# Root, sigmoid and SiLU leave ScalarE: powers on GpSimd and tanh in a hybrid decoder layer

## The chip, the cores and the metric

The kernel runs on the 8 cores of one Trainium2 chip. Each core takes one prompt sequence of 2048 tokens and 16 of the 128 decode rows, with all weights; the cores exchange nothing. The metric is the device time of the slowest core in microseconds. The profile shows one execution on that core, number 6.

## What is computed

Two layers, each of four parts, run over the prompt rows and the decode rows:

```python
def _rmsnorm(x, g):
    y = x * lax.rsqrt(jnp.mean(x * x, axis=-1, keepdims=True) + EPS)
    return y * g

h = _rmsnorm(x, g_mix)
proj = h @ w_in                      # u, v | xm | o_pre | ig, fg
u, v = split(gelu(z_gm)); v = _rmsnorm(v, gm_v_g)
y_gm = u * (tril(W_s) @ v + b)       # chunks of 128 positions
conv_act = silu(causal_conv(xm))     # depthwise, 4 taps
q, k = conv_act @ wq, conv_act @ wk * 128**-0.5;  v = xm @ wv
hc = _rmsnorm(mlstm(q, k, v, ig, log_sigmoid(fg)))   # per head of 128
y_ml = sigmoid(o_pre) * (hc + ml_skip * conv_act)
x = x + concat(y_gm, y_ml) @ w_out
x = x + cross_attention(_rmsnorm(x, g_xa), memory)   # softmax over 256 tokens
x = x + square(relu(_rmsnorm(x, g_ffn) @ w_up)) @ w_down
```

## The kernel before

Every operation is recorded by a helper (`MM`, `TR`, `ACT`, `VE`, `DMA`, lines 215 to 228) in a list per engine, with the tiles that it reads and writes. `flush` emits each list in the order in which it was recorded, with semaphore waits in front of an operation for the last writer and the readers of its tiles, on its own engine too except on PE. So each engine works through its list in program order, and an operation that waits holds everything behind it. In the profile one line stands for a helper: L216 matmul, L219 transpose, L222 ACT, L225 DVE or POOL, L228 DMA.

The whole prompt stays in SBUF as `xP` (16 tiles of 128 rows). Weights that are cast to bf16 come by DMAs issued on POOL (`eng="pool"`), everything else by SP. Matmul outputs rotate through two PSUM banks (`rot`).

`normT` (line 291) normalises one tile and transposes it: ACT squares with an accumulated sum, ACT takes the root of mean + eps, DVE takes the reciprocal, DVE multiplies by it and by the gain into `hn`, PE transposes in two halves through `PT`, ACT copies each half out. It serves the mixer, the attention and the FFN; the last lines of `build_nc` (from 402) do the same without the transposes for the output.

`mixer_prompt` (line 431) runs over 8 groups of 256 tokens. A group has, in the order of the lists: two `normT`; the u blocks with gelu; for each of two chunks the v block with gelu, square, root (line 495), reciprocal and product `vtok`; a POOL copy of the last three columns of the previous group to the front of `xmT` (`xmh`, line 502); four xm blocks, copied by ACT to `xmT` (which waits for `xmh`) and cast by POOL to `xmb`; four o blocks with sigmoid (line 518); two gate blocks `G`; the conv, for each of four column blocks a chain of four DVE operations on `cacc` (two buffers) and SiLU to `caT` (line 536); the gate chain `G`, with exp and ln; q, k, v; and for each chunk the mLSTM, with a normalisation in `small` (root at line 627, four columns) and the product of `ytmp` with `sigo`. The residual add to `xP` ends the group.

`mixer_sample` (688) does the same for 16 rows. `attention` (865) issues its weight DMAs at its start, then runs over groups of four tiles: four `normT`, the query blocks, for each tile the maximum on DVE, exp on ACT, transposes, and at the end the output projection. `ffn` (1074) runs over two halves of eight tiles: first the `normT` of the half (and in the second half that of the decode rows), then four quarters of the hidden width. Each quarter records the DMAs of `Wup` and `Wdn` on POOL (2 MB each, two buffers), the up blocks with relu on ACT, the square on POOL (`aT`), and the down blocks:

```python
    for half in range(2):
        for j in range(ntile):
            c.normT(xP[:, t, :], 128, hfT[:, :, j * 128:(j + 1) * 128], ...)
        if half == 1:
            c.normT(xS[:, :], R, hfT[:, :, 1024:1024 + R], ["xS"], [("hfT", 8)])
        for fq in range(4):
            DMA(Wup[:, wb], ..., [("Wup", wb)], eng="pool")
            DMA(Wdn[:, wb], ..., [("Wdn", wb)], eng="pool")
```

The table loads of ACT (`ACT_TABLE_LOAD`) are not in the source: the compiler puts one ahead of an activation whose function is not in the loaded set.

Of the kernel before, what the change touches and what calls it, by code (L numbers as in the profile page):

```python
# [18 lines left out]
NS = 16  # L19
# [181 lines left out]
def build_nc(stages=("mix", "mixs", "attn", "attns", "ffn")):  # L201
# [4 lines left out]
    with ExitStack() as top:  # L206
# [105 lines left out]
        S.add("pool", lambda e: e.memset(zero4[:], 0.0), (), ["zero4"])  # L312
        for _n, _v in dict(nc=nc, S=S, I=I, O=O, sbt=sbt, MM=MM, TR=TR, ACT=ACT, VE=VE, DMA=DMA, xP=xP, xS=xS,
                           identf=identf, identb=identb, maskst=maskst, onesf=onesf, sel4=sel4,
                           selb=selb, gbc=gbc, junk=junk, hn=hn, nst=nst, PS=PS, PT=PT, rot=rot, normT=normT,
                           load_gain=load_gain, zero4=zero4, make_sel16=make_sel16).items():
            setattr(c, _n, _v)
        for l in range(DEPTH):
            if "mix" in stages or "mixs" in stages:
              with ExitStack() as ms:  # L320
# [5 lines left out]
                gobc = sbt(ms, "gobc", [128, 512], F32)  # L326
                pcol = sbt(ms, "pcol", [128, 24], F32)
# [9 lines left out]
                with ExitStack() as wsc:  # L337
# [21 lines left out]
                    VE("tensor_copy", ["A"], ["pcol"], out=pcol[:], in_=PS[:, 2, 0:24])  # L359
# [14 lines left out]
                    if "mixs" in stages:  # L374
                        normT(xS[:, :], NS, hTs[:, :, :], ["xS"], ["hTs"])
                        cols = [(0, 512), (512, 1024), (1024, 1536), (1536, 2048), (2048, 2056)]
                        dsts = [(Z.us, AF.Gelu_apprx_tanh, "us"), (Z.vs, AF.Gelu_apprx_tanh, "vs"), (Z.xms, AF.Copy, "xms"),
                                (Z.os, AF.Sigmoid, "os"), (Z.zg, AF.Copy, "zg")]
# [20 lines left out]
        with ExitStack() as fs:  # L399
            yo = sbt(fs, "yo", [128, 2, D], F32)  # L400
            load_gain(I["norm_f_g"])
            for t in range(NT + 1):
                R = 128 if t < NT else NS
                xin = xP[:, t, :] if t < NT else xS[:, :]
                xk = [("xP", t)] if t < NT else ["xS"]
                b2, b4 = t % 2, t % 8
                ss = nst[0:R, b4, 0:1]
                rs_ = nst[0:R, b4, 1:2]
                ACT(junk[0:R, b2, :], xin, AF.Square, xk, [("junk", b2), ("nst", b4)], accum_out=ss)
                ACT(rs_, ss, AF.Sqrt, [("nst", b4)], [("nst", b4)], scale=1.0 / D, bias=EPS)  # L410
                VE("reciprocal", [("nst", b4)], [("nst", b4)], out=rs_, in_=rs_)
# [19 lines left out]
def mixer_prompt(c, st, l, W):  # L431
# [13 lines left out]
    caT = sbt("caT", [128, 4, GW], BF16)  # L445
    sigo = sbt("sigo", [128, 4, GW], BF16)
# [28 lines left out]
    for g in range(NT // GT):  # L475
# [11 lines left out]
        for j in range(GT):  # L487
# [7 lines left out]
            ACT(vst[:, j, 1:2], vst[:, j, 0:1], AF.Sqrt, [("vst", j)], [("vst", j)], scale=1.0 / 512, bias=EPS)  # L495
            VE("reciprocal", [("vst", j)], [("vst", j)], out=vst[:, j, 1:2], in_=vst[:, j, 1:2])
# [30 lines left out]
        for cc in range(4):  # L527
# [8 lines left out]
            ACT(caT[:, cc, :], acc, AF.Silu, [("cacc", b2)], [("caT", cc)])  # L536
# [65 lines left out]
        for j in range(GT):  # L602
# [85 lines left out]
def mixer_sample(c, st, l, W, Z):  # L688
# [53 lines left out]
    ACT(gs[:, 0, 1:2], gs[:, 0, 0:1], AF.Sqrt, [gkey(0)], [gkey(0)], scale=1.0 / 512, bias=EPS)  # L742
    VE("reciprocal", [gkey(0)], [gkey(0)], out=gs[:, 0, 1:2], in_=gs[:, 0, 1:2])
# [15 lines left out]
    ACT(ca_s[:, :], s1, AF.Silu, [sk(1)], ["ca_s"])  # L759
# [83 lines left out]
    ACT(g_(12), g_(12), AF.Sqrt, [gkey(12)], [gkey(12)], scale=1.0 / 128, bias=EPS)  # L843
    VE("reciprocal", [gkey(12)], [gkey(12)], out=g_(12), in_=g_(12))
# [4 lines left out]
    VE("tensor_tensor", [sk(0), kos], ["yml"], out=ymix_s[:, 512:1024], in0=s0, in1=os_[:, :], op=ALU.mult)  # L849
# [330 lines left out]
```

How the kernel before makes its waits and increments, by code:

```python
        def emit_engine(e, eng):  # L118
# [11 lines left out]
                        need[s] = v  # L130
                if op.dma and op.prev_dma is not None:
                    s, v = ("d", op.dsem), op.prev_dma.dval
                    if need.get(s, 0) < v:
                        need[s] = v
                for s, v in need.items():
                    if known.get(s, 0) >= v:
                        continue
                    known[s] = v
                    semh = sched.dsems[s[1]] if s[0] == "d" else sched.sem[s[1]]
                    eng.wait_ge(semh, v)
                    sched.n_instr += 1
                ins = op.fn(eng)
                sched.n_instr += 1
                if op.dma:
                    ins.then_inc(sched.dsems[op.dsem], 16)
                elif op.inc:
                    ins.then_inc(sched.sem[e], 1)
            if e == "sp":
                for i, last in enumerate(sched.dlast):
                    if last is None or known.get(("d", i), 0) >= last.dval:
                        continue
                    if final or not last.persist:
                        known[("d", i)] = last.dval
                        eng.wait_ge(sched.dsems[i], last.dval)
```

## Time and profile before

| | |
|---|---|
| median of 2 runs | 4809.22 us (4762.62 and 4855.82) |
| the profiled execution | 4758.24 us, span 4756.7 us |
| spans of the eight cores | 4716.8 to 4756.7 us |
| mean granted TensorE clock, core 6 | 0.726 of full speed |
| busy: PE, DVE, ACT, POOL | 57%, 26%, 26%, 11% of the span |
| layer 0: mixer groups, attention, FFN | about 88 to 890, 1150 to 1565, 1757 to 2385 us |

Busy shares are averages over stages with different limits. The timeline gives for each instruction its start and length, and in brackets how long its engine had been idle and which instruction released it; so the reader can follow who waits for whom.

### The profile page before, as it was taken

To read this page: it belongs to the slowest core of one execution; us is meant where nothing else is said; L and a number is where in the kernel's file an instruction comes from. 1 tells how busy PE (TensorE), PEld (TensorE's weight loads), DVE (VectorE), ACT (ScalarE), POOL (GpSimd) and SP (SyncE) were. 2 spreads that over 40 slices of the span, in tenths; PEclk is the share of its full clock that TensorE was granted. 3 is DMA by queue.
4 is the path that set the end of the run, shared out by engine and by line. 5 is a ranking of instruction groups with operands and counts; after the bars stand their busy time and mean duration, and the time that the engine had idled before them with its cause. 6 is when DMAs were issued, how large, how long until landed. Compare 5 with 4: busy or idle time off the path is not lost. (4 is left out here: it accounts for less than half of the span.)

```text
span 4756.7 us, 41680 instructions; the slowest of 8 cores (4716.8 to 4756.7 us)
## 1 busy us (share of the span) xinstructions
PE 2722.4 (57%) x13212; PEld 1410.5 (30%) x13212; DVE 1236.9 (26%) x2539; ACT 1222.0 (26%) x2608; POOL 529.5 (11%) x549
## 2 busy tenths in 40 slices
PE   1454555454544657959834554544345456598785
PEld 1332333231222223424423333322222222243342
DVE  0333333320222311112213333333212223112113
ACT  1333333202333112121123333331033321211212
POOL 1000000000000603312200000000000015032221
PEclk9666666556766688979956666665577776799898
DMA  6000000025000452423240000001420005433131
GB/s 139 1 1 1 1 1 0 9 69 106 0 0 1 159 156 43 74 36 68 36 68 1 1 1 0 1 1 35 96 53 1 0 31 176 116 71 71 36 71 76
DMA packets 112692, 214.88 MB, mean 45 GB/s; under 512 B 7520, under 2 KB 42392, under 8 KB 112448
## 3 DMA queue, kind: packets, MB, share of 16 engines
q0 software_dynamic: 49152, 97.29, 11.8%
q1 hardware_dynamic: 63328, 114.94, 7.3%
q8 instruction: 111, 1.82, 0.2%
q14 instruction: 101, 0.83, 0.1%
HBM read 287.60 MB, written 21.91 MB: 65 GB/s over the span
## 5 line engine op out<-in xcount | busy, mean ns | idle before, releaser
L225 DVE TENSOR_TENSOR xP<-PS,xP 128x512 f32<-128x512 f32 x384 | 265.4, 691 | 1054.9 <-PE PS L216 1054.7
L216 PE MATMUL PS<-Wdn,aT 128*128 128x512 bf16 (+1 forms) x2176 | 485.6, 386 | 38.6 <-POOL aT L225 34.1
L216 PE MATMUL PS<-hfT,Wup 128*128 128x512 bf16 (+1 forms) x2560 | 475.6, 342 | 38.0 <-ACT rl L222 38.0
L219 PE MATMUL PT<-identb,hn 128*128 128x128 bf16 (+1 forms) x848 | 113.3, 280 | 509.4 <-DVE hn L225 422.8
L225 POOL TENSOR_TENSOR aT<-rl 128x512 bf16<-128x512 f32 (+1 forms) x320 | 279.6, 874 | 861.5 <-ACT rl L222 849.9
L222 ACT ACT_TABLE_LOAD x171 | 219.4, 1283 | 558.6 <-DVE gs L225 276.4
L222 ACT ACTIVATE rl<-PS 128x512 f32<-128x512 f32 (+1 forms) x320 | 158.1, 513 | 747.1 <-PE PS L216 715.7
L216 PE MATMUL PS<-hT,Win 128*128 128x256 bf16 (+1 forms) x1792 | 279.7, 324 | 97.3 <-ACT vg L222 40.5
L216 PEld LDWEIGHTS PS<-hfT,Wup 128*128 128x128 bf16 x2560 | 220.5, 98 | 293.3 <-issue 57.6
L216 PEld LDWEIGHTS PS<-Wdn,aT 128*128 128x128 bf16 (+1 forms) x2176 | 213.2, 99 | 307.8 <-issue 63.3
L216 PEld LDWEIGHTS PS<-hT,Win 128*128 128x128 bf16 (+1 forms) x1792 | 196.6, 113 | 180.9 <-issue 123.7
L219 PEld LDWEIGHTS PT<-identb,hn 128*128 128x128 bf16 (+1 forms) x848 | 68.1, 120 | 562.2 <-issue 562.2
L225 POOL CAST xmb<-xmT 128x256 bf16<-128x256 f32 x64 | 34.5, 552 | 1251.1 <-ACT xmT L222 1234.1
L219 PE MATMUL PT<-identb,Pn 128*128 128x128 bf16 x256 | 32.4, 306 | 233.4 <-DVE Pn L225 233.4
L225 POOL TENSOR_TENSOR prod<-Kt,qb 128x1024 f32<-128x1024 f32 x64 | 148.3, 2340 | 45.9 <-ACT qb L222 31.8
L219 PE MATMUL PT<-identb,hct 128*128 128x128 bf16 x128 | 18.7, 300 | 233.6 <-DVE hct L225 233.6
L216 PE MATMUL PS<-Vt,Pm 128*16 128x256 f32 x512 | 121.6, 395 | 40.7 <-DMA Vt<-cv 28.0
L216 PE MATMUL PS<-Wout,hT 128*128 128x512 bf16 x512 | 140.7, 443 | 0.0
L216 PE MATMUL PS<-hq_s,sel 16*128 16x512 f32 x128 | 114.4, 1043 | 42.9 <-ACT qb L222 41.0
L282 POOL TENSOR_SCALAR_AFFINE_SELECT sel<-onesf 16x2048 f32<-16x2048 f32 x4 | 8.0, 1996 | 1154.8 <-POOLq L156 1154.8
L216 PE MATMUL PS<-hxT,Wcq 128*128 128x512 bf16 x512 | 131.8, 426 | 7.1 <-ACT hxT L222 7.1
L219 PE MATMUL PS<-identf,G 4*128 4x4 f32 x96 | 14.3, 240 | 203.0 <-DVE G L225 203.0
(260 smaller groups left out, 3555.5 us busy)
## 6 DMA issues: line engine op xcount, KB each, us to landing
Kt<-ck SPq DMA_DIRECT2D x32, 1024.0 KB, 5.4
Vt<-cv SPq DMA_DIRECT2D x32, 1024.0 KB, 5.6
Wup<-w_up POOLq DMA_DIRECT2D x16, 2048.0 KB, 15.4
Wdn<-w_down POOLq DMA_DIRECT2D x16, 2048.0 KB, 24.5
Win<-w_in POOLq DMA_DIRECT2D x16, 514.0 KB, 26.9
xP<-xp SPq DMA_DIRECT2D x4, 2048.0 KB, 14.6
C0t<-sC SPq DMA_DIRECT2D x16, 512.0 KB, 4.2
C_s<-C0t SPq DMA_DIRECT2D x16, 512.0 KB, 3.2
```

The lines of the kernel that those rows point to most:

```text
L216: S.add("pe", lambda e: e.matmul(out, lhsT=lhsT, rhs=rhs, start=start, stop=stop), r, w)
L219: S.add("pe", lambda e: e.transpose(out, in_, ident), r, w)
L222: S.add("act", lambda e: e.activation(out=out, in_=in_, func=func, **kw), r, w)
L225: S.add(eng, lambda e: getattr(e, meth)(**kw), r, w)
L282: S.add("pool", lambda e: e.affine_select(out=t[:], in_=onesf[0:16, 0:128].unsqueeze(1).to_broadcast([16, 16, 128]), pattern=[[1, 16], [0, ...
```

## The change

The roots leave ACT. `rstd` puts two operations on POOL, a multiply-add and a power with the exponent -0.5 out of a constant tile, where ACT took a root and DVE a reciprocal; it is called in `normT`, in the output normalisation, for the v rows, for `small` and twice in `mixer_sample`. Sigmoid becomes a tanh of half the argument, and SiLU a tanh with a DVE product behind it: sigmoid(z) is 0.5 (1 + tanh(z/2)). The halves go into constants that are set up once a layer: the conv weights and the skip weights in `pcol`, and the gain `gobch`. The gate product takes `sigo + 1` times `ytmp`, as a form with a scalar. The order in which everything else is recorded is as before.

```diff
+        mhalf = sbt(top, "mhalf", [128, 4], F32)
+        S.add("pool", lambda e: e.memset(mhalf[:], -0.5), (), ["mhalf"])
+        def rstd(out, in_, scale, mh, r, w):
+            VE("tensor_scalar", r, w, eng="pool", out=out, in0=in_, scalar1=scale, scalar2=EPS, op0=ALU.mult, op1=ALU.add)
+            VE("tensor_tensor", list(w) + ["mhalf"], w, eng="pool", out=out, in0=out, in1=mh, op=ALU.pow)
...
@@ normT
-            ACT(rs_, ss, AF.Sqrt, [("nst", b4)], [("nst", b4)], scale=1.0 / D, bias=EPS)
-            VE("reciprocal", [("nst", b4)], [("nst", b4)], out=rs_, in_=rs_)
+            rstd(rs_, ss, 1.0 / D, mhalf[0:R, 0:1], [("nst", b4)], [("nst", b4)])
...
@@ per layer
-                    VE("tensor_copy", ["A"], ["pcol"], out=pcol[:], in_=PS[:, 2, 0:24])
+                    VE("tensor_scalar", ["A"], ["pcol"], out=pcol[:], in0=PS[:, 2, 0:24], scalar1=0.5, scalar2=None, op0=ALU.mult)
+                    VE("tensor_scalar", ["gobc"], ["gobch"], out=gobch[:], in0=gobc[:], scalar1=0.5, scalar2=None, op0=ALU.mult)
...
@@ mixer_prompt
-            ACT(vst[:, j, 1:2], vst[:, j, 0:1], AF.Sqrt, [("vst", j)], [("vst", j)], scale=1.0 / 512, bias=EPS)
-            VE("reciprocal", [("vst", j)], [("vst", j)], out=vst[:, j, 1:2], in_=vst[:, j, 1:2])
+            c.rstd(vst[:, j, 1:2], vst[:, j, 0:1], 1.0 / 512, c.mhalf[:, 0:1], [("vst", j)], [("vst", j)])
...
-            ACT(sigo[:, cc, :], ps, AF.Sigmoid, [pk], [("sigo", cc)])
+            ACT(sigo[:, cc, :], ps, AF.Tanh, [pk], [("sigo", cc)], scale=0.5)
...
-            ACT(caT[:, cc, :], acc, AF.Silu, [("cacc", b2)], [("caT", cc)])
+            ACT(tht[:, b2, :], acc, AF.Tanh, [("cacc", b2)], [("tht", b2)])
+            VE("scalar_tensor_tensor", [("tht", b2), ("cacc", b2)], [("caT", cc)], out=caT[:, cc, :], in0=tht[:, b2, :],
+               scalar=1.0, in1=acc, op0=ALU.add, op1=ALU.mult)
...
-            ACT(sm(4), sm(4), AF.Sqrt, [smk], [smk], scale=1.0 / 128, bias=EPS)
-            VE("reciprocal", [smk], [smk], out=sm(4), in_=sm(4))
+            c.rstd(sm(4), sm(4), 1.0 / 128, v22(c.mhalf[:, 0:4]), [smk], [smk])
...
-            VE("tensor_tensor", ["ytmp"] + [("sigo", h) for h in range(4)], [("hT", j)], out=hT[:, 4:8, sl],
-               in0=ytmp[:], in1=sigo[:, :, sl], op=ALU.mult)
+            VE("scalar_tensor_tensor", ["ytmp"] + [("sigo", h) for h in range(4)], [("hT", j)], out=hT[:, 4:8, sl],
+               in0=sigo[:, :, sl], scalar=1.0, in1=ytmp[:], op0=ALU.add, op1=ALU.mult)
...
@@ mixer_sample: two roots as above, SiLU and the gate
-    ACT(ca_s[:, :], s1, AF.Silu, [sk(1)], ["ca_s"])
+    ACT(s2, s1, AF.Tanh, [sk(1)], [sk(2)], scale=0.5)
+    VE("scalar_tensor_tensor", [sk(1), sk(2)], ["ca_s"], out=ca_s[:, :], in0=s2, scalar=1.0, in1=s1, op0=ALU.add, op1=ALU.mult)
+    VE("tensor_scalar", ["ca_s"], ["ca_s"], out=ca_s[:, :], in0=ca_s[:, :], scalar1=0.5, scalar2=None, op0=ALU.mult)
```

## Rows read from the trace of the kernel before

**Rows 1.** The page's head: span of the profiled execution.

```profile
span 4756.7 us, 41680 instructions; the slowest of 8 cores (4716.8 to 4756.7 us)
```

**Rows 2.** By stretches, mixer groups of layer 0: length, busy us, clock, DMA.

```profile
88.00:890.00 802.00, 411.72 (x2228) 257.92 (x2228) 278.04 (x695) 275.74 (x623) 18.95 (x39) 0.66 0.00 1
```

**Rows 3.** Groups by line on the page: count, busy us, mean ns, idle before.

```profile
L222 ACT ACT_TABLE_LOAD x171 | 219.4, 1283 | 558.6 <-DVE gs L225 276.4
```

**Rows 4.** The same group within the eight mixer groups of layer 0.

```profile
L222 ACT ACT_TABLE_LOAD x65 | 83.4, 1283 | 31.6 <-PE PS L216 25.1 <-DVE small L225 4.9
```

**Rows 5.** Timeline of ACT, one mixer group: start, length, instruction, idle before.

```profile
405.40 1.28 ACT L222 ACT_TABLE_LOAD   x1
...
408.21 0.60 ACT L222 ACTIVATE vg<-PS 128x512 f32<-128x512 f32 x1
...
409.43 0.19 ACT L222 ACTIVATION_READ_ACCUMULATOR junk<-vg 128x1 f32 x1
...
411.10 0.64 ACT L222 ACTIVATE xmT<-PS 128x256 f32<-128x256 f32 x2
...
415.76 1.28 ACT L222 ACT_TABLE_LOAD   x1 [0.47 <-PE PS L216]
...
421.90 1.28 ACT L222 ACT_TABLE_LOAD   x1
...
425.99 0.42 ACT L222 ACTIVATE caT<-cacc 128x256 bf16<-128x256 f32 x1 [2.07 <-DVE cacc L225]
```

**Rows 6.** Timeline of the second tile's normalisation in that group.

```profile
390.78 0.19 ACT L222 ACTIVATION_READ_ACCUMULATOR junk<-xP 128x1 f32 x1
391.06 0.20 ACT L222 ACTIVATE nst<-nst 128x1 f32<-128x1 f32 x1
391.37 0.16 DVE L225 RECIPROCAL nst<-nst 128x1 f32<-128x1 f32 x1 [4.34 <-ACT nst L222]
391.63 1.28 DVE L225 SCALAR_TENSOR_TENSOR hn<-xP,nst,gbc 128x1024 bf16<-128x1024 f32 x1
```

**Rows 7.** Timeline of the same group: PE's v rows, DVE's conv, POOL's copy.

```profile
401.93 3.62 PE L216 MATMUL PS<-Win,hT 128*128 128x512 bf16 x16
...
423.72 0.41 DVE L225 TENSOR_SCALAR cacc<-xmT,pcol 128x256 f32<-128x256 f32 x1 [6.39 <-ACT caT L222]
...
426.33 1.66 DVE L225 SCALAR_TENSOR_TENSOR cacc<-xmT,pcol,cacc 128x256 f32<-128x256 f32 x3
427.91 0.41 DVE L225 SCALAR_TENSOR_TENSOR G<-G 4x256 f32<-4x256 f32 x1
...
428.19 0.20 POOL L225 COPY xmT<-xmT 128x12 f32<-128x12 f32 x1 [12.31 <-DVE cacc L225]
```

**Rows 8.** Timeline of POOL in layer 0's FFN.

```profile
1758.92 0.94 POOL L228 DMA_DIRECT2D Wup<-w_up  x1 [96.44 <-POOLq L156]
...
1841.56 0.94 POOL L228 DMA_DIRECT2D Wup<-w_up  x1
...
2107.73 0.21 POOL L225 TENSOR_TENSOR aT<-rl 128x16 bf16<-128x16 f32 x1 [0.20 <-POOL aT L225]
```

**Rows 9.** Timelines of ACT and PE at the first FFN half's first matmul.

```profile
1806.01 0.19 ACT L222 ACTIVATION_READ_ACCUMULATOR junk<-xP 128x1 f32 x1
...
1810.10 5.21 PE L216 MATMUL PS<-hfT,Wup 128*128 128x512 bf16 x15
```

**Rows 10.** DMA issues, first and last FFN half: count, KB, us to landing.

```profile
Wup<-w_up POOLq DMA_DIRECT2D x1, 2048.0 KB, 20.2
...
Wup<-w_up POOLq DMA_DIRECT2D x1, 2048.0 KB, 13.7
```

**Rows 11.** Timeline of ACT, first attention group.

```profile
1197.35 1.28 ACT L222 ACT_TABLE_LOAD   x1 [3.00 <-DVE sms L225]
```

**Rows 12.** Groups of DVE by line and shape, whole span.

```profile
L225 DVE SCALAR_TENSOR_TENSOR vtok<-vg,vst,gvbc 128x512 bf16<-128x512 f32 x32 | 26.5, 828 | 3.3
...
L225 DVE TENSOR_TENSOR hT<-ytmp,sigo 128x512 bf16<-128x512 bf16 x32 | 13.6, 425 | 3.3
```

More of the change, by code:

```diff
@@ L312, in build_nc @@
         S.add("pool", lambda e: e.memset(zero4[:], 0.0), (), ["zero4"])
+        mhalf = sbt(top, "mhalf", [128, 4], F32)
[3 more added lines that the diff above has]
+            VE("tensor_tensor", list(w) + ["mhalf"], w, eng="pool", out=out, in0=out, in1=mh, op=ALU.pow)
+        c.rstd = rstd
+        c.mhalf = mhalf
         for _n, _v in dict(nc=nc, S=S, I=I, O=O, sbt=sbt, MM=MM, TR=TR, ACT=ACT, VE=VE, DMA=DMA, xP=xP, xS=xS,
@@ L326, in build_nc @@
                 gobc = sbt(ms, "gobc", [128, 512], F32)
+                gobch = sbt(ms, "gobch", [128, 512], F32)
                 pcol = sbt(ms, "pcol", [128, 24], F32)
@@ L366, in build_nc @@
                     W = Ctx()
-                    for _n, _v in dict(Win=Win, Wout=Wout, wq=wq, wk=wk_, wv=wv, gvbc=gvbc, gobc=gobc, pcol=pcol,
+                    for _n, _v in dict(Win=Win, Wout=Wout, wq=wq, wk=wk_, wv=wv, gvbc=gvbc, gobc=gobc, gobch=gobch, pcol=pcol,
                                        bif=bif, WsT=WsT, bsr=bsr).items():
@@ L377, in build_nc @@
                         dsts = [(Z.us, AF.Gelu_apprx_tanh, "us"), (Z.vs, AF.Gelu_apprx_tanh, "vs"), (Z.xms, AF.Copy, "xms"),
[L378 removed]
+                                (Z.os, AF.Tanh, "os"), (Z.zg, AF.Copy, "zg")]
                         for (c0, c1), (dst, fn, dk) in zip(cols, dsts):
@@ L383, in build_nc @@
                                    [("Win", k), "hTs"], [pk])
-                            ACT(dst[:, :], ps[0:NS, 0:c1 - c0], fn, [pk], [dk])
+                            ACT(dst[:, :], ps[0:NS, 0:c1 - c0], fn, [pk], [dk], **({"scale": 0.5} if dk == "os" else {}))
                     S.flush()
@@ L409, in build_nc @@
                 ACT(junk[0:R, b2, :], xin, AF.Square, xk, [("junk", b2), ("nst", b4)], accum_out=ss)
-                ACT(rs_, ss, AF.Sqrt, [("nst", b4)], [("nst", b4)], scale=1.0 / D, bias=EPS)
-                VE("reciprocal", [("nst", b4)], [("nst", b4)], out=rs_, in_=rs_)
+                rstd(rs_, ss, 1.0 / D, mhalf[0:R, 0:1], [("nst", b4)], [("nst", b4)])
                 VE("scalar_tensor_tensor", xk + [("nst", b4), "gbc"], [("yo", b2)], out=yo[0:R, b2, :], in0=xin,
@@ L445, in mixer_prompt @@
     caT = sbt("caT", [128, 4, GW], BF16)
+    tht = sbt("tht", [128, 2, GW], BF16)
     sigo = sbt("sigo", [128, 4, GW], BF16)
@@ L632, in mixer_prompt @@
                    in0=PSB[:, h // 2, h % 2, 0:128], scalar=small[:, b2, 5, h // 2, h % 2:h % 2 + 1],
-                   in1=W.gobc[:, h * 128:(h + 1) * 128], op0=ALU.mult, op1=ALU.mult)
+                   in1=W.gobch[:, h * 128:(h + 1) * 128], op0=ALU.mult, op1=ALU.mult)
             for h in range(4):
@@ L741, in mixer_sample @@
     ACT(c.junk[0:R, 0, 0:512], vs[:, :], AF.Square, [kvs], [("junk", 0), gkey(0)], accum_out=gs[:, 0, 0:1])
-    ACT(gs[:, 0, 1:2], gs[:, 0, 0:1], AF.Sqrt, [gkey(0)], [gkey(0)], scale=1.0 / 512, bias=EPS)
-    VE("reciprocal", [gkey(0)], [gkey(0)], out=gs[:, 0, 1:2], in_=gs[:, 0, 1:2])
+    c.rstd(gs[:, 0, 1:2], gs[:, 0, 0:1], 1.0 / 512, c.mhalf[0:R, 0:1], [gkey(0)], [gkey(0)])
     VE("scalar_tensor_tensor", [kvs, gkey(0), "gvbc"], ["vn"], out=vn[:, :], in0=vs[:, :], scalar=gs[:, 0, 1:2],
@@ L842, in mixer_sample @@
     VE("tensor_reduce", [sk(1)], [gkey(12)], out=g_(12), in_=v4(s1), axis=AX.X, op=ALU.add)
-    ACT(g_(12), g_(12), AF.Sqrt, [gkey(12)], [gkey(12)], scale=1.0 / 128, bias=EPS)
-    VE("reciprocal", [gkey(12)], [gkey(12)], out=g_(12), in_=g_(12))
+    c.rstd(g_(12), g_(12), 1.0 / 128, c.mhalf[0:R, 0:4], [gkey(12)], [gkey(12)])
     VE("tensor_tensor", [sk(0), gkey(12)], [sk(0)], out=v4(s0), in0=v4(s0), in1=bc4(g_(12), R), op=ALU.mult)
@@ L848, in mixer_sample @@
     VE("tensor_tensor", [sk(0), sk(1)], [sk(0)], out=s0, in0=s0, in1=s1, op=ALU.add)
-    VE("tensor_tensor", [sk(0), kos], ["yml"], out=ymix_s[:, 512:1024], in0=s0, in1=os_[:, :], op=ALU.mult)
+    VE("tensor_scalar", [sk(0)], [sk(0)], out=s0, in0=s0, scalar1=0.5, scalar2=None, op0=ALU.mult)
+    VE("scalar_tensor_tensor", [sk(0), kos], ["yml"], out=ymix_s[:, 512:1024], in0=os_[:, :], scalar=1.0, in1=s0,
+       op0=ALU.add, op1=ALU.mult)
     for hf in range(2):
```

## The prediction

> **What bounds the kernel now.** First the page's head: the profiled execution has a span of 4756.7 us [rows 1] and a time of 4758.2 us, 1.5 us more. The median of the two plain runs, 4809.2 us, lies between 4762.6 and 4855.8; the profiled execution sits at the lower one, so I add to 4758.2. Next the view by stretches. In the eight mixer groups of layer 0 the engines are busy 412 (PE), 278 (DVE) and 276 us (ACT) of 802 [rows 2]: none is full, so a chain from engine to engine sets the time, and an edit is worth what it takes out of that chain or puts in. Then the groups by line: ACT loads function tables 171 times, 1283 ns each, 219 us in all [rows 3], and 65 of these fall in those 802 us [rows 4], eight per group of 256 tokens. Last the timeline of one group, to see which of them the chain waits for, and the start of an FFN half, because the change gives work to POOL, and POOL also issues the weight transfers.
>
> **What the change takes away.** In the mixer the square roots, sigmoid and SiLU each force a load; afterwards gelu, tanh and exp/ln are left. Look at the v rows [rows 5]: load at 405.40, square root, load, second gelu only at 408.21. The 2.81 us between are two loads of 1.28, the root of 0.20 and 0.05 of slack, so a load costs 1.3 us where it is exposed, and nothing more follows it.
> The Trainium skill (ScalarE: Activation LUTs, What ACT_TABLE_LOAD costs) adds 1380 ns of drain to the 1283 ns of every switch. This trace doesn't show it: two switches and the root fit in 2.81 us. By the page the sum below would come out some 121 us lower; that is the fourth rival.
>
> **What the change adds: a hop to POOL.** Before, a normalisation runs from the end of the read of the sum, 390.97, through root and reciprocal, to the start of hn at 391.63: 0.66 us [rows 6]. After it: a hop to POOL (0.20, as from the DVE chain ending at 427.99 to POOL at 428.19 [rows 7]), a one-column multiply-add, the wait of POOL on itself (0.20 [rows 8]), the power, and the hop to DVE (0.11, as from 391.26 to 391.37 [rows 6]). The nearest POOL arithmetic, a product of 128x16, takes 0.21 us [rows 8]; I take 0.15 for the multiply-add, which has one tensor operand, and 0.21 + p for the power. Sum 0.87 + p, so +0.21 + p wherever the path goes through it. No row shows a power. At the low end p is 0; at the high end I take the costliest short POOL instruction, a weight issue of 0.94 us [rows 8], which makes p 0.73. An elementwise operation is nearer to the product, so p = 0.1 per column, and 0.4 for the four columns of `small`.
>
> **FFN.** The weight DMA stands behind the loop of normalisations in the program. POOL had nothing in that loop, so it issued Wup at 1758.92, 51 us before the first Wup matmul at 1810.10 [rows 8, 9]. It works its queue in order: the next Wup, with its buffer free, starts at 1841.56 with no idle time before it, directly behind the last product [rows 8]. After the change Wup stands behind the last power. The last sum of squares is read by 1806.20, 3.90 us before the matmul [rows 9]. POOL is done 0.76 later (0.87 without the hop to DVE), and Wup lands 20.2, 16.7, 14.8 and 13.7 us after its issue in the four halves (65.4 together; first and last shown [rows 10]). The matmul itself comes 0.21 later for the tile's own chain. Taking the 3.90 for all four, PE waits 65.4 + 4 x 0.76 - 4 x 4.11 = 52.0 us. With all four at 13.7 it is 41, with all at 20.2 it is 67. Wdn, queued next, has the whole up-projection to land. Normalisations on the path: seven and eight tiles in two halves, two layers (the first tile is hidden by the gain transfer or by the matmuls of the half before), 30 x 0.21 = +6.3, +30p.
>
> **Attention.** Per group of four tiles one exp load stands between the maximum and the first exp [rows 11]: eight groups, -10.3 us. The root's load lies under the output projection and gives nothing. Three of four tiles are exposed: 24 x 0.21 = +5.0, +24p. Net -5.3 + 24p.
>
> **Mixer, per group.** (a) Normalising the second tile: +0.21 + p; the first waits for the residual adds on DVE: 0. (b) v rows: PE has the second block at 401.93 + 3.62 = 405.55 [rows 7], so with a hop of 0.15 (between the two above) the gelu starts at 405.70 instead of 408.21 and its sum is read at 407.11 instead of 409.62 [rows 5]. But the copy of the conv's first three columns is a POOL instruction, and xmT waits for it. Before, it ran at 428.19, right after the conv [rows 7]; now it stands behind the second power. xmT starts at 407.11 + 0.76 + 0.20 + 0.11 = 408.18 + p instead of 411.10: -2.9. (c) Conv: the load before SiLU at 421.90 [rows 5] goes, so the first tanh starts at 418.98 if all between keeps its length, 4.2 earlier. Now the other side. DVE used to run two conv chains ahead while ACT was busy, and then idled 6.39 us for caT [rows 7]. After the change every chain ends in a DVE product that waits for the tanh of the same chain, and the next chain is queued behind it on an in-order engine. A chain of four operations takes 2.13 (two from 423.72 to 427.99 [rows 7]), so one product 0.53; SiLU took 0.42 [rows 5], I give tanh 0.40. The first product starts at 418.98 + 0.40 + 0.11 = 419.5. Each further column block costs product 0.53, chain 2.13, hop 0.11, tanh 0.40, hop 0.11: 3.28. The fourth product starts at 429.3, the gate chain at 429.8 instead of 427.91 [rows 7]: +1.9. That keeps a load before tanh and PE as slow as it was. Without that load it is +0.6. PE ran the v rows' sixteen 512-column matmuls in 3.62 us [rows 7]; the four blocks between xmT and the sigmoid are the same work in 32 of 256 columns, and from xmT at 411.10 they lasted until the load at 415.76 [rows 5]. At the v rows' rate I estimate 0.9 less, -0.3. I take +0.9 (+p), a little above the middle, since every change of function in the rows so far has brought a load. (d) `small`: the first chunk loses a load, 0.21 - 1.28 = -1.07; the second +0.21; each + 4p. (e) The gate product becomes a form with scalar, 0.828 for 0.425 [rows 12]; exposed in the first chunk: +0.40.
> Sum 0.21 + 0.9 - 1.07 + 0.21 + 0.40 = +0.65, 16 groups +10.4, with 32p + 32 x 4p. So eight loads become three, and almost nothing of it arrives: the conv gives it back. Ends for (c): -19 and +16 us.
>
> Edits at zero: the halved gains and constants, set up once a layer under weight transfers; the final normalisation, under its output transfers; the sample rows, where two exposed loads and four short DVE operations per layer are about equal.
>
> **Sum.** 52.0 + 6.3 - 5.3 + 10.4 = +63.4, and (86 + 128)p = +21.4 at p = 0.1: +84.8. 4758.2 + 84.8 = **4843 us**, 1.8% over the profiled execution.
>
> **Rivals.**
> *The power is dear.* Place: 86 one-column and 32 four-column powers on the path. With p = 0.73 for either width: 63.4 + 86 x 0.73 + 32 x 0.73 = +150, 4908 us; with the time growing per column, 4978. It decides (over 2%, 4853) from p = 0.15, close to what I took. For it: POOL is the one engine whose instruction no row prices. Against: 0.21 us for a whole product.
> *The saved loads arrive.* If conv chains don't queue behind the tanh, (c) is -4.2 instead of +0.9: 16 x -5.1 = -82, 4761 us. For it: DVE idles half the group. Against: 6.39 us of idle on caT already shows DVE waiting in order.
> *The weights are there anyway.* If Wup is issued ahead of the powers, or lands within 4 us: -52, 4791 us. Against it stand the landings of 13.7 us and more.
> *A load costs more than its row.* If every exposed switch drags a hidden wait along, 5 x 16 + 8 = 88 exposed loads give back more than was counted; as long again as the load itself, 1.28, that is 113 us, 4730 us. Against: 0.05 us of slack in the stretch of two loads [rows 5].
> The Trainium skill's page named above would make it 1.38 us each, 121 us and 4722 us in all.
> That the rewrite brings no fewer loads (tanh wanting a table each time) is the upper end of (c), inside the forecast.
>
> **How the numbers follow.** About 2% is what a measurement of this kernel can tell from no change, that is below 4663 or above 4853. Chances: forecast 0.50 with its own range 4792 to 4880 (ends of (c), of the landings, p from 0 to 0.2); dear power 0.28; loads arrive 0.12; weights there 0.07; dearer loads 0.03. Above 4853 lie most of the dear power (0.26) and the upper part of the forecast (0.19): slower 0.45. Below 4663 lie only the arriving and the dearer loads together: 0.04. Within 2%: 0.51. For 8 in 10 the range must reach into the dear power up to about half its length, 4930, and down to the loads arriving, 4765.
>
> **What would show it.** In the trace after: Wup issued at the end of the normalisation loop, and PE idle 9 to 16 us before the first Wup matmul of each half; two or three table loads per mixer group; DVE waiting for tanh once per column block; xmT waiting for POOL; POOL's power at 0.2 to 0.4 us. The prediction is wrong if the power takes 0.6 us or more, if Wup is issued at the head of the FFN, or if a mixer group is shorter by over 3 us.

## The result and the profile after

The changed kernel is 0.7% slower: the ratio of its times to those of the kernel before is 1.0074, with a 95% interval from 1.0056 to 1.0092, about +35 us. Its profiled execution took 4784.72 us where that of before took 4758.24, +26.5 us. The prediction said 4843, from 4765 to 4930, with a chance of 0.51 that the change stays within 2% either way. It did, and the range held; the point lies 58 us above the profiled execution. One of its large terms came out almost to the microsecond, in part by luck, and two others were wrong in opposite directions.

The page's head and one of its groups by line (count, then busy us and mean ns, then the idle time before them and what ended it) answer to [rows 1, 9]:

```profile
span 4783.2 us, 41672 instructions; the slowest of 8 cores (4751.7 to 4783.2 us)
...
L216 PE MATMUL PS<-hfT,Wup 128*128 128x512 bf16 (+1 forms) x2510 | 468.3, 340 | 92.5 <-DMA Wup<-w_up 51.7
```

PE now waits 51.7 us for Wup on this core; on the eight cores of that execution the four waits add to between 42.5 and 59.5 us, 48.8 in the median. The load groups of the kernel after, in the same 802 us as [rows 4]:

```profile
L222 ACT ACT_TABLE_LOAD x15 | 19.2, 1283 | 22.2 <-PE PS L216 14.6 <-DVE G L225 7.5
```

So 65 loads became 15, two per group: tanh runs between gelu and exp without a load of its own. In the whole program it is 47 instead of 171. Fifty loads fewer in one layer are 64 us of ACT; what became of them is seen in stage lengths. The table gives, against the kernel before, the median over the eight cores of the time from the first matmul of a stage to the first of the next. Mixer and FFN are sums over both layers (in the kernel before, a layer's mixer takes 805.7 us); "all" runs from the first mixer matmul to the final normalisation.

| kernel | mixer | FFN | all | profiled us | ratio, 95% |
|---|---|---|---|---|---|
| before | 0 | 0 | 0 | 4758.2 | |
| changed | -23.8 | +60.4 | +23.9 | 4784.7 | 1.0074, 1.0056 to 1.0092 |
| weights_first | -25.1 | +14.3 | -15.7 | 4749.4 | 0.9935, 0.9894 to 0.9977 |
| conv_order | -78.1 | +56.4 | -29.0 | 4727.6 | none |
| tanh_only | +71.0 | +2.6 | +80.6 | 4840.7 | 1.0173, 1.0058 to 1.0288 |
| rstd_only | -78.8 | +66.0 | -11.7 | 4755.7 | 0.9932, 0.9884 to 0.9981 |
| silu_back | -78.9 | +58.0 | -28.6 | 4737.3 | 0.9942, 0.9902 to 0.9981 |
| silu_back_weights | -79.5 | +16.5 | -59.0 | 4754.7 | 0.9811, 0.9643 to 0.9979 |
| pe_filled | -24.1 | +5.7 | -16.5 | 4749.2 | 0.9949, 0.9896 to 1.0002 |
| power_twice | +82.2 | +85.5 | +184.5 | 4996.3 | 1.0413, 1.0214 to 1.0612 |
| copy_first | -25.8 | +68.5 | +33.5 | 4787.9 | 1.0053, 1.0034 to 1.0073 |
| silu_back_root | -78.5 | +2.0 | -88.0 | 4671.6 | 0.9818, 0.9801 to 0.9835 |
| conv_order_root | -78.4 | -1.8 | -88.1 | 4679.4 | none |
| all_mends | -104.7 | +0.1 | -113.5 | 4649.3 | 0.9777, 0.9760 to 0.9794 |

Two kernels have no ratio, since only one undisturbed execution of each was left, and in the execution of silu_back_weights that was profiled cores 0 to 3 had a lower clock (0.719 to 0.725, against 0.730 to 0.734), so its row is read on cores 4 to 7 below. The FFN's sum repeats only within some 12 us (kernels whose FFN is that of the changed one have +56.4 to +68.5), the mixer's within 1 or 2 (with SiLU back, -78.5 to -79.5); smaller differences are not read.

The FFN's start in the kernel after, timeline of POOL, then of PE:

```profile
1807.22 0.55 POOL L225 TENSOR_TENSOR nst<-nst,mhalf 128x1 f32<-128x1 f32 x1
1807.73 0.97 POOL L228 DMA_DIRECT2D Wup<-w_up  x1
```

```profile
1810.84 0.59 PE L219 MATMUL PT<-identb,hn 128*128 128x128 bf16 x4 [0.84 <-ACT hfT L222]
1825.85 6.36 PE L216 MATMUL PS<-hfT,Wup 128*128 128x512 bf16 x22 [14.43 <-DMA Wup<-w_up]
```

The transfer leaves directly behind the last power, and PE stands 14.43 us. The price of the power, groups of POOL by line and shape:

```profile
L225 POOL TENSOR_TENSOR nst<-nst,mhalf 128x1 f32<-128x1 f32 x116 | 68.4, 590 | 17.5 <-POOL nst L225 1.1
L225 POOL TENSOR_TENSOR small<-small,mhalf 128x4 f32<-128x4 f32 x32 | 32.5, 1014 | 4.7
```

And one mixer group, the timeline of ACT, then of DVE, to be laid beside [rows 5, 7] (subtract 4.68 us from the times there):

```profile
401.86 0.19 ACT L222 ACTIVATION_READ_ACCUMULATOR junk<-vg 128x1 f32 x1
403.39 0.66 ACT L222 ACTIVATE xmT<-PS 128x256 f32<-128x256 f32 x2 [1.34 <-POOL xmT L225]
...
406.80 0.38 ACT L222 ACTIVATE sigo<-PS 128x256 bf16<-128x256 f32 x1 [0.49 <-PE PS L216]
...
411.63 0.40 ACT L222 ACTIVATE tht<-cacc 128x256 bf16<-128x256 f32 x1
```

```profile
412.14 0.42 DVE L225 SCALAR_TENSOR_TENSOR caT<-tht,cacc 128x256 bf16<-128x256 bf16 x1 [5.89 <-ACT tht L222]
...
415.27 0.42 DVE L225 SCALAR_TENSOR_TENSOR caT<-tht,cacc 128x256 bf16<-128x256 bf16 x1 [0.62 <-ACT tht L222]
...
421.67 0.43 DVE L225 SCALAR_TENSOR_TENSOR caT<-tht,cacc 128x256 bf16<-128x256 bf16 x1 [0.62 <-ACT tht L222]
422.01 0.40 DVE L225 SCALAR_TENSOR_TENSOR G<-G 4x256 f32<-4x256 f32 x1
```

On the clock of the kernel before, tanh starts at 416.31 where SiLU started at 423.20, 6.9 us earlier; the gate chain starts at 426.69 where it started at 427.91, 1.2 earlier. 5.7 of the 6.9 us are gone in the convolution. For all groups together, the table below has medians over 24 to 28 groups on four cores, in us from the start of the group's first hn:

| | before | changed | tanh_only | rstd_only | conv_order | pe_filled | copy_first |
|---|---|---|---|---|---|---|---|
| second hn | 5.49 | 5.97 | 5.43 | 5.97 | 5.96 | 5.44 | 5.97 |
| first xmT | 24.80 | 22.34 | 24.90 | 22.29 | 22.40 | 25.03 | 21.25 |
| first gate function (sigo) | 31.81 | 25.75 | 31.82 | 26.97 | 25.81 | 29.70 | 24.63 |
| first tanh or SiLU | 37.96 | 30.58 | 36.56 | 33.12 | 30.64 | 35.85 | 29.55 |
| gate chain | 42.67 | 41.01 | 47.07 | 37.82 | 37.45 | 40.56 | 40.06 |
| first residual add | 94.05 | 93.63 | 99.16 | 89.97 | 90.36 | 92.46 | 92.68 |
| next group | 99.99 | 99.09 | 105.35 | 95.60 | 95.68 | 98.95 | 98.94 |

### The profile page after: what moved, and what is told of

The parts are those of the page before. It is cut to its first block and busy times, and to the rows that moved or that the text cites. A ratio compares the mean times of both kernels' runs of the same rounds, so it can differ in the third digit from the quotient of the medians.

```text
span 4783.2 us, 41672 instructions; the slowest of 8 cores (4751.7 to 4783.2 us)
## 1 busy us (share of the span) xinstructions
PE 2641.2 (55%) x13050; PEld 1381.4 (29%) x13212; DVE 1240.5 (26%) x2420; ACT 1027.9 (21%) x2293; POOL 686.0 (14%) x932
## 3 DMA queue, kind: packets, MB, share of 16 engines
q0 software_dynamic: 49152, 97.29, 11.7%
## 5 line engine op out<-in xcount | busy, mean ns | idle before, releaser
L216 PE MATMUL PS<-hfT,Wup 128*128 128x512 bf16 (+1 forms) x2510 | 468.3, 340 | 92.5 <-DMA Wup<-w_up 51.7
L216 PE MATMUL PS<-Wdn,aT 128*128 128x512 bf16 (+1 forms) x2132 | 475.6, 382 | 40.9 <-POOL aT L225 36.1
L216 PE MATMUL PS<-hT,Win 128*128 128x256 bf16 (+1 forms) x1792 | 243.1, 299 | 40.0 <-ACT xmT L222 23.3
L225 POOL TENSOR_SCALAR nst<-nst 128x1 f32<-128x1 f32 (+1 forms) x123 | 26.3, 214 | 1506.3 <-ACT junk L222 1504.7
L225 DVE SCALAR_TENSOR_TENSOR hn<-xP,nst,gbc 128x1024 bf16<-128x1024 f32 x96 | 123.1, 1282 | 370.6 <-POOL nst L225 345.7
L216 PEld LDWEIGHTS PS<-hT,Win 128*128 128x128 bf16 (+1 forms) x1792 | 182.0, 104 | 101.5 <-issue 61.3
L219 PE MATMUL PS<-identf,G 4*128 4x4 f32 x96 | 14.4, 241 | 270.1 <-DVE G L225 270.1
L216 PE MATMUL PS<-hxT,Wcq 128*128 128x512 bf16 x496 | 127.2, 422 | 10.5 <-ACT hxT L222 10.1
```

The costliest lines, as they stand in the source:

```text
L216: S.add("pe", lambda e: e.matmul(out, lhsT=lhsT, rhs=rhs, start=start, stop=stop), r, w)
L219: S.add("pe", lambda e: e.transpose(out, in_, ident), r, w)
L225: S.add(eng, lambda e: getattr(e, meth)(**kw), r, w)
```

## The experiments

### One part each: tanh alone, the roots alone

The first keeps the kernel before but for the rewriting of sigmoid and SiLU; the second keeps it but for the roots on POOL.

```diff
 tanh_only, in the changed kernel:
-            VE("tensor_scalar", r, w, eng="pool", ..., op0=ALU.mult, op1=ALU.add)
-            VE("tensor_tensor", list(w) + ["mhalf"], w, eng="pool", ..., op=ALU.pow)
+            ACT(out, in_, AF.Sqrt, r, w, scale=scale, bias=EPS)
+            VE("reciprocal", w, w, out=out, in_=out)
 rstd_only, in the changed kernel (gate and halved gains likewise):
-            ACT(tht[:, b2, :], acc, AF.Tanh, ...)
-            VE("scalar_tensor_tensor", ..., out=caT[:, cc, :], in0=tht[:, b2, :], ...)
+            ACT(caT[:, cc, :], acc, AF.Silu, [("cacc", b2)], [("caT", cc)])
```

> The kernel before with sigmoid and SiLU written by tanh alone; the square roots stay on ACT with DVE's reciprocal, so POOL computes nothing new. Theory (the conv queue costs, the saved root loads pay): seven loads per mixer group instead of eight; the first tanh starts about 1.3 us before the SiLU did, then four products of which each waits for its tanh at 3.13 us a block: the gate chain starts about 4.4 us later than before and the gate product costs 0.4 us more; 16 groups, +55 to +80 us against the kernel before (about +1.4%). FFN and attention as before. Rival (the conv chains don't cost anything, a function change saved is a load saved): 16 x (-1.3 + 0.4), about -14 us against the kernel before.

> The kernel before with the square roots alone moved to POOL; sigmoid and SiLU stay on ACT. Theory: four loads per mixer group instead of eight (the four of the roots are gone), xmT starts about 2.9 us earlier and, as DVE still runs its conv chains ahead of ACT, this reaches the gate chain: a mixer group is 2 to 4 us shorter, -32 to -64 us in 16 groups; the FFN loses as much as in the changed kernel, +52 to +58 us, attention gives 4 to 9 us back; sum -20 to +20 us against the kernel before. Rival (the power and the hop eat what the loads give, and the changed kernel's gain in the mixer comes from tanh): a mixer group no shorter than before, sum +45 us or more.

Measured: tanh alone 1.0173 and +71.0 us in the mixer, 4.4 per group, inside the +55 to +80; the roots alone 0.9932, the mixer -78.8, 4.9 per group, above the 2 to 4 expected, and the FFN +66.0. So the change is a good part and a bad part. Four loads of 1.28 would be 5.1 us per group, but that the 4.9 come so near is no sign that the loads pay in full. By the table, xmT comes 2.5 us earlier, which is what the three loads ahead of it leave after the hops to POOL and the wait for its copy; another 2.3 us (7.01 to 4.68) are won between xmT and the gate, where both kernels have one load and none of the root. A section below shows that this is PE's clock. Tanh, which saves one more load or two, costs 55 us net when it joins the roots (-23.8 against -78.8). From the first tanh or SiLU to the gate chain it takes 10.4 to 10.5 us with tanh, 4.7 with SiLU.

### The convolution: SiLU back, and another order for tanh

```diff
 silu_back, in the changed kernel:
-            ACT(tht[:, b2, :], acc, AF.Tanh, [("cacc", b2)], [("tht", b2)])
-            VE("scalar_tensor_tensor", ..., out=caT[:, cc, :], ...)
+            ACT(caT[:, cc, :], acc, AF.Silu, [("cacc", b2)], [("caT", cc)], scale=2.0)
 conv_order, in the changed kernel:
             ACT(tht[:, b2, :], acc, AF.Tanh, [("cacc", b2)], [("tht", b2)])
-            VE("scalar_tensor_tensor", ..., out=caT[:, cc, :], ...)
+            if cc >= 1:
+                ca_prod(cc - 1)
+        ca_prod(3)
```

> The changed kernel with one part undone: caT is again one SiLU on ACT (with a scale of 2, as the conv weights stay halved); the gate stays tanh, the roots stay on POOL. Theory (the product behind tanh makes every conv chain queue, 10.4 us from the first tanh to the gate chain, where the kernel before took 6.0 us from the SiLU's load to the gate chain): one load more per mixer group, yet the gate chain comes 4.3 us earlier; 16 groups, 65 to 75 us under the changed kernel, about 35 us (0.7%) and up to 50 under the kernel before. Rival (the load that SiLU brings back costs what the queue did): within 10 us of the changed kernel, 25 us or more above the kernel before.

> The changed kernel with one reordering on DVE: the convolution chain of column block cc+1 is recorded ahead of the product that makes caT of block cc, so that DVE has a chain to run while ACT computes the tanh. Theory (each chain queues behind the tanh of the block before it, four times a group, 3.13 us a block): the step per block falls to DVE's own 2.7 us (chain 2.13 and product 0.53), and the gate chain behind the convolution starts 1.5 to 2.5 us earlier in each of 16 groups; the whole is 24 to 40 us shorter than the changed kernel, so about level with the kernel before. Rival (DVE's total work in this stretch, not its order, sets the time, or the wait moves to the exp load behind it): the gate chain starts within 0.5 us of where it did, and the whole changes by less than 8 us.

Measured: the mixer is 55 us shorter than the changed kernel's with SiLU back (expected 65 to 75) and 54 us shorter with tanh in another order (expected 24 to 40). The theory held in both, against both rivals, with the sizes off: 10 us too much in the first, and at least 14 too little in the second. The timeline of DVE in the kernel with the other order:

```profile
395.05 1.68 DVE L225 SCALAR_TENSOR_TENSOR cacc<-xmT,pcol,cacc 128x256 f32<-128x256 f32 x3
396.66 0.40 DVE L225 TENSOR_SCALAR cacc<-xmT,pcol 128x256 f32<-128x256 f32 x1
397.17 1.66 DVE L225 SCALAR_TENSOR_TENSOR cacc<-xmT,pcol,cacc 128x256 f32<-128x256 f32 x3
402.63 0.42 DVE L225 SCALAR_TENSOR_TENSOR caT<-tht,cacc 128x256 bf16<-128x256 bf16 x1 [3.80 <-ACT tht L222]
...
405.26 0.42 DVE L225 SCALAR_TENSOR_TENSOR caT<-tht,cacc 128x256 bf16<-128x256 bf16 x1
...
408.93 0.41 DVE L225 SCALAR_TENSOR_TENSOR G<-G 4x256 f32<-4x256 f32 x1
```

Here DVE runs the second chain while ACT is still busy with the gate, and the next two products follow without waiting (the last waits 0.28 us), 2.6 us apart instead of 3.1. The expectation had counted the faster step, but not the second chain that now lies wholly under ACT's work. The operations are the same as in the changed kernel. It is their order on an in-order engine that cost 54 us.

### The FFN: weights first, or the root back on ACT

```diff
 weights_first, in the changed kernel:
     for half in range(2):
+        load_w(0, wi % 2)        # Wup, Wdn of the half's first quarter
         ntile = 8
 silu_back_root, beside SiLU back:
+    normT(..., root=True) in the FFN: AF.Sqrt on ACT, reciprocal on DVE
```

> The changed kernel with one move: in each FFN half the first Wup and Wdn transfers are recorded ahead of the loop of normalisations, so that POOL issues them before it takes up any power. Theory (the transfers are late because they stand behind the powers on POOL): the waits of PE for Wup, 14.4 us per half and 51.7 us over four halves in the changed kernel, are gone; the stage that ends with the first Wup matmul is about 13 us shorter in each layer and so is the second half; the whole is 45 to 52 us shorter than the changed kernel, so 10 to 17 us (0.2 to 0.4%) under the kernel before. Rival (the longer normalisation, hop and power, is what lengthens the FFN): at most 10 us shorter than the changed kernel, so 25 us or more (0.5%) above the kernel before.

> Both mends at once: SiLU back in the convolution, and the first weight transfers of each FFN half issued ahead of its normalisations. Theory (two losses at different places of the changed kernel, which add): 65 to 75 us of the convolution and about 42 us of the weights, 107 to 117 us under the changed kernel, 75 to 85 us (1.6 to 1.8%) under the kernel before. Rival (the gain of one is lost in a wait of the other, or in the clock): less than 60 us under the changed kernel, less than 30 us (0.6%) under the kernel before.

> The changed kernel with SiLU back in the convolution and, in the FFN alone, the square root back on ACT with DVE's reciprocal, so that POOL has nothing ahead of the weight transfers and no hop lies in the normalisation. Theory (the FFN's loss has two terms, the weight wait of about 42 us and the hop of 30 x 0.44, and both go): the FFN stages as in the kernel before, 55 us less than in the changed one; with the 62 us of SiLU back, 112 to 122 us under the changed kernel, 80 to 90 us (1.7 to 1.9%) under the kernel before. Rival (the root brings its table load back into the FFN, per half one or more): at most 45 us of the 55.

With the transfers ahead of the powers the FFN loses 14.3 us instead of 60.4, a gain of 46.1, about the 48.8 that the median core had waited, and no wait for Wup is left. The whole is 39.6 us shorter than the changed kernel (23.9 + 15.7), less than the 45 to 52 expected and far from the rival's 10. PE at the same place in that kernel:

```profile
1805.91 0.59 PE L219 MATMUL PT<-identb,hn 128*128 128x128 bf16 x4 [0.84 <-ACT hfT L222]
1806.29 9.93 PE L216 MATMUL PS<-hfT,Wup 128*128 128x512 bf16 x34
```

What is left, 14.3 us over 30 tiles, is 0.48 us per normalisation, the price of the hop with its power (in the mixer's table the second hn comes 0.48 later as well); the root on ACT takes that away too (+2.0). The two losses add, nearly: SiLU back and weights first are 90 us shorter than the changed kernel from the first mixer matmul to the end (4541 against 4631 on cores 4 to 7; expected 107 to 117, and 55 + 46 = 101 by the parts), SiLU back and the root 112 (expected 112 to 122). The ratio of the former is uncertain (0.9643 to 0.9979), that of the latter is 0.9818.

### Every power twice

```diff
 power_twice, in the changed kernel:
+            VE("tensor_tensor", list(w) + ["mhalf"], ["scr"], eng="pool", out=scr..., in0=out, in1=mh, op=ALU.pow)
             VE("tensor_tensor", list(w) + ["mhalf", "scr"], w, eng="pool", out=out, in0=out, in1=mh, op=ALU.pow)
```

> The changed kernel with every power on POOL done twice, the first into a scratch tile, the second with the result that is used. Theory (the powers stand on the path where the prediction put them, 86 of one column and 32 of four): each pays a second power and POOL's wait on itself, about 0.59 + 0.15 and 1.01 + 0.15 us; 86 x 0.74 + 32 x 1.16 = 101 us above the changed kernel, with 75 to 115 as the bounds. Rival (most powers lie beside other work, so their price hardly matters): less than 25 us above the changed kernel.

Measured: 160 us above the changed kernel (184.5 less 23.9), not 101 and outside the bounds of 75 to 115; the rival, at less than 25, is much further off. The powers stand on the path, and in the mixer they cost more than their length: 106 us in 16 groups, 6.6 each, where two hops and two powers of `small` make 3.8. Part of the rest is the clock. Before the third xm block PE now waits 2.44 us instead of 1.51, and then, by stretches (length, busy time of PE, PEld, DVE, ACT, POOL, granted clock, DMA share, GB/s):

```profile
425.50:428.00 2.50, 2.02 (x13) 1.58 (x14) 2.19 (x5) 1.00 (x3) 1.00 (x3) 0.73 0.03 7
428.00:430.00 2.00, 2.00 (x11) 1.34 (x10) 0.51 (x1) 0.38 (x1) 0.63 (x2) 0.50 0.00 0
```

### Does PE's idle time under the loads cost a second time?

Between xmT and the gate, the changed kernel is faster than the saved load explains. In the kernel before, PE waits 2.54 us ahead of the second xm block and 1.62 ahead of the third, while ACT loads tables:

```profile
408.95 1.03 PE L216 MATMUL PS<-hT,Win 128*128 128x256 bf16 x8 [2.54 <-ACT vg L222]
...
411.61 4.94 PE L216 MATMUL PS<-hT,Win 128*128 128x256 bf16 x32 [1.62 <-ACT xmT L222]
```

In the changed kernel only the second of these waits is left:

```profile
403.92 7.24 PE L216 MATMUL PS<-hT,Win 128*128 128x256 bf16 x64 [1.51 <-ACT xmT L222]
```

The stretches behind the waits in the kernel before, and at the same place in the changed one:

```profile
411.60:413.50 1.90, 1.89 (x10) 1.34 (x11) 1.80 (x3) 0.14 (x1) 1.20 (x2) 0.50 0.03 9
413.50:415.00 1.50, 1.50 (x12) 1.21 (x11) 0.94 (x4) 0.49 (x2) 0.58 (x1) 0.74 0.01 5
```

```profile
403.90:405.80 1.90, 1.88 (x18) 1.71 (x19) 1.59 (x5) 0.54 (x2) 1.03 (x3) 1.00 0.03 9
```

In the kernel before, the granted clock is 0.50, the 1.2 GHz level, and 10 matmuls pass in the time of 18. To tell the clock from the loads, the kernel before got spare matmuls, and kept all its loads:

```diff
 pe_filled, in the kernel before, behind the first and second xm block:
+            for _ in range({0: 9, 1: 6}.get(cc, 0)):
+                MM(PS[:, 2, :], hT[:, 0, 0:128], Win[:, 0, 512:1024], True, True, ..., ["A"])
```

> The kernel before with one addition: in each mixer group PE runs 9 spare matmuls of 512 columns behind the first xm block and 6 behind the second, into a bank that nothing reads then, so that it doesn't stand idle for 2.54 and 1.62 us while ACT loads tables. Nothing else is changed. Theory (idling behind the table loads is why the granted clock stands at 0.50 between 411.6 and 413.5 us of the kernel before, and 1.00 at the same place of the changed one): the third and fourth xm blocks take 0.87 us instead of 1.33, SiLU and the gate chain come 0.9 to 1.3 us earlier; 16 groups, 10 to 20 us (0.2 to 0.4%) under the kernel before. Rival (the pace of these blocks is ACT's, the clock plays no part, or the spare work only delays the real): from level to 15 us above the kernel before.

```profile
408.50:410.40 1.90, 1.90 (x18) 1.71 (x19) 1.60 (x3) 0.52 (x2) 1.50 (x3) 1.00 0.00 0
```

The waits are now 0.59 and 0.34 us and the clock is 1.00. From xmT to the gate it takes 4.67 us instead of 7.01 (medians, one load of 1.28 in both), the gate chain comes 2.1 us earlier, and the mixer is 24.1 us shorter, as much as the whole change gave. That is more than the 0.9 to 1.3 us and the 10 to 20 us expected, which were read from the group at 411: there the clock was back at 1.00 before the fourth xm block ended, while in ten of the sixteen groups of that core it stayed at 0.50 past the fourth block, and a block of eight matmuls took 1.71 us. The interval of the ratio just touches 1 (0.9896 to 1.0002), so the stage lengths carry this, with the clock rows. Useless work, added, gained 16 us over the whole and 24 in the mixer.

The roots alone had the same effect without any spare work (4.68 us from xmT to the gate): with their loads gone, the wait of 2.54 us is gone.

### The column copy ahead of the powers

```diff
 copy_first, in the changed kernel: the copy into xmT[:, :, 0:3] ("xmh") is recorded
 ahead of the loop over the v rows instead of behind it
```

> The changed kernel with one move: POOL's copy of the convolution's first three columns is recorded ahead of the v rows, so that it no longer stands behind their two powers. Theory (xmT waits for that copy, 1.34 us in the changed kernel, as the prediction's step b says): xmT starts 1.2 to 1.4 us earlier, as soon as ACT has read the second sum, and the gate chain with it; 16 groups, 15 to 25 us under the changed kernel. Rival (the second vtok product on DVE, which needs the second power anyway, or PE, holds the rest back): less than 5 us.

> As the kernel with SiLU back and the FFN's root on ACT, and POOL's column copy ahead of the v rows besides. Theory (three losses at three places, which add): 62 + 55 + 20 us under the changed kernel, 95 to 110 us (2.0 to 2.3%) under the kernel before. Rival (with SiLU back, DVE's two chains ahead and the second vtok hold the convolution, so the earlier xmT is lost): no better than the kernel without the moved copy.

The copy alone moves nothing: the mixer is 2 us shorter, the ratio 1.0053 beside 1.0074. The step did happen: xmT starts 1.1 us earlier, as soon as the second sum is read, and the gate chain 0.95 (0.85 and 0.86 over all 128 groups of the eight cores, since there the second hn comes at about 5.92 in some groups and at about 6.32 in more than half). It is lost at the group's end, where from the first residual add to the next group it takes 6.26 us instead of 5.46. The stretches of the output projection, in this kernel and then in the changed one, both on core 0:

```profile
470.90:477.40 6.50, 6.50 (x26) 2.70 (x25) 3.85 (x6) 1.67 (x3) 0.75 (x2) 0.80 0.00 0
```

```profile
470.10:476.60 6.50, 6.22 (x28) 2.61 (x26) 3.68 (x7) 1.67 (x3) 0.74 (x2) 0.96 0.00 0
```

So neither expectation named the place: nothing was held back in the convolution. The clock was granted differently further on, 0.80 to 0.86 at this place in the eight groups of layer 0 on this core against 0.93 to 0.99. Why the lower level falls there in one kernel and not in the other isn't settled by these runs. In the kernel with all mends the same copy gave 26 us of mixer (-104.7 against -78.5), and there the end of the group stayed as it was (5.84 us after 5.78, medians over all 128 groups): 113.5 us in all against the 95 to 110 expected, and 0.9777, the fastest version.

### Tanh in the right order, with the FFN mended

> The changed kernel with the reordered convolution (a chain ahead of the product before it) and, in the FFN alone, the root back on ACT. Theory (order on DVE, not tanh itself, was the cost in the convolution; with it tanh does as well as SiLU): the mixer stages within 4 us per layer of those with SiLU back, the FFN as in the kernel before, 80 to 90 us (1.7 to 1.9%) under the kernel before. Rival (tanh's product costs DVE time that the order can't hide): at least 20 us worse than with SiLU back.

The edits are those of conv_order and of the FFN root above. The mixer is at -78.4 and with SiLU at -78.5: the same. The whole is 88 us under the kernel before, in the 80 to 90 expected. Tanh was not the cost, its place in DVE's queue was.

## Why the prediction was right, and where two errors met

**The FFN term held.** It said that Wup stands behind the last power and PE waits 52.0 us; PE waited 51.7, 14.43 and 14.36 in layer 0's halves. That it fits to 0.3 us is luck: the sum took the landings of one core of the kernel before, 13.7 to 20.2 us, and the kernel after has 42.5 to 59.5 us of waiting, by core, as its transfers land in 13.5 to 18.9. The stage sum of +60.4 stands against 52.0 + 6.3 + 3.0 = 61.3. Inside it two differences cancel: the hop was too cheap (9.3 said, 14.3 measured), and the wait was worth 46.1, not 52.0.

**The power was mis-sized.** The term p = 0.1 is, from 0.55 less 0.21, 0.34 for one column (0.38 by the mean over the program), and for four columns 1.01 - 0.21 = 0.80 where 0.4 was taken. The condition of the first rival, p over 0.15, was met: 86 x 0.24 + 32 x 0.40 = 33 us more than the sum held. A product of 128x16 in 0.21 us was the wrong neighbour: on one column a multiply-add took 0.19 us and a power 0.55, so the kind of operation decided. The upper end of 0.73 held the one column; taken for either width, as the rival did, it lies under the 0.80 of four.

**Step (c) was the other error.** It forecast +0.9 us (+p), so +1.0 per group at the gate chain, apart from step (a). The medians say -1.7 with the +0.48 of step (a) in it, so -2.1. Its mechanism is right and shown: each chain queues behind the tanh before it (waits of 0.62 to 0.74 us per block), a block takes 3.13 to 3.26 us where 3.28 was worked out, and tanh put onto the saved roots gives 55 us back. What failed is the start. From xmT to the first tanh the step took off one load. Measured, xmT to the gate fell from 7.01 to 3.41 and the gate to the first tanh from 6.15 to 4.83: two loads of 1.28, and 2.3 us that were never ACT's but PE's at half clock. The low end of -0.3 did take the second load away, but gave the pace 0.9 us. That figure came from one group, [rows 5], where xmT to sigo is 5.95; in five of that layer's eight groups on the same core it is 7.16 or 7.17. The row was a mild one. The sentence that every change of function had so far brought a load was true of the rows, and no ground for tanh.

**The rest of the group.** xmT was to come 2.9 us less p earlier, apart from step (a): it comes 2.5 earlier in the median, and 2.9 counted from the second hn, with the copy waiting for POOL as said (1.34 us). The second tile's normalisation costs +0.48 (said 0.31). From the gate chain to the first residual add the group is 1.24 us longer (said +0.34); the power of `small`, 1.01 where 0.61 was taken, twice, is 0.8 of these 0.9.

**How it adds up.** The mixer was put at 10.4 + 16 = +26.4 and is -23.8, attention at -2.9 and is -6.2, the FFN at 61.3 and is 60.4. The point was 58 us too high. Step (c) alone put it 16 x 3.1 = 50 too high, and the dearer power and the second tile worked against that with 16 x (0.17 + 0.90) = 17 in the mixer; 8 us lie at the ends of the groups (5.46 for 5.94, which no term named), 3 in attention, and the remaining 14 are spread over small differences and aren't traced. So the result is nearer to the forecast than step (c) by itself would have left it, because the power was wrong the other way. Of the rivals, the arriving loads name 4761 us, near the outcome, but for a cause that is false: the chains do queue. The weights were not there anyway. Dearer loads: an exposed load did give back more than its 1.28 us, not by a wait on ACT but by PE's clock behind it (2.3 us per group, got back in pe_filled with every load kept), and that is 37 us in 16 groups, not the 113 of this rival. On ACT itself two loads and a root take 2.81 us [rows 5]. By the drain of 1380 ns that the Trainium skill states beside every load (ScalarE: Activation LUTs, What ACT_TABLE_LOAD costs) the two switches alone would take 5.3 us, as an estimate from its figures; the measurement decides, and no such drain is seen here.

**The signs it named.** Wup behind the last power, PE idle 14.4 us, two loads a group, DVE waiting once per block and xmT waiting for POOL are all in the rows above. The power at 0.2 to 0.4 us is not: it took 0.55 to 0.59 on one column, just under the 0.6 us that it named as a sign of being wrong, and 1.01 on four, over it.

## What to carry to other kernels

Count what an edit puts into each in-order queue, not only what it removes: 124 table loads went away, and two queues (POOL's weight issue behind the powers, DVE's chains behind the products) took all that this gave and more. Both losses went when something else stood in the queue, or the same things in another order, and with the column copy moved as well the kernel is 2.2% faster than before. Size a step from all its repetitions, not from one group that happens to be shown. And don't price a saved instruction by dividing a gain by a count: 4.9 us for four loads looked like their 5.1, and nearly half of it was the clock.

## What the runs showed of the hardware

PE's idle time has a second price. Behind waits of 2.54 and 1.62 us the granted clock was 0.50, behind 2.44 us in power_twice also 0.50, and behind 1.51 us in the changed kernel, or 0.59 and 0.34 in pe_filled, it was 1.00; matmuls of 256 columns took 1.33 to 1.71 us a block of eight instead of 0.87. So short stalls of ACT showed up as slow matmuls later. Copy_first also lost what it had won at a lower granted clock (0.80 for 0.96 at a group's end), but what lowered it there isn't shown. POOL's power costs 0.55 us for one column and 1.01 for four; spread evenly, that is an estimate of 0.15 for each further column.
